# The end of a two-block transformer kernel: the last product in two token blocks, each with its own norm root and store

## The chip, the cores and the metric

The kernel runs on one core of one Trainium2 chip. The metric is the device time of one execution in microseconds (us), lower is better. Before the change the median of three runs is 1117.45 us (1116.27 to 1118.85).

The engines are TensorE (PE, matmuls; PEld is its weight load), VectorE (DVE), ScalarE (ACT), GpSimd (POOL) and SyncE (SP, which issues most of the DMAs). Each works through its own list of instructions in order; semaphores tie the lists together.

## The reference, cut to what matters

The whole computation is two blocks of a language model on 256 tokens of 1024 features, in float32. Only its last step matters for the change: the feed-forward product of the second block, added to the residual x with a factor of one half, and then a norm over the features of each token.

```python
def rmsnorm_2(x, g):
    x32 = x.astype(jnp.float32)
    y = x32 * lax.rsqrt(jnp.mean(x32 * x32, axis=-1, keepdims=True) + RMS_EPS)
    return (y * g.astype(jnp.float32)).astype(x.dtype)

def swiglu(h, w_gate, w_up, w_down):
    return (jax.nn.silu(h @ w_gate) * (h @ w_up)) @ w_down
...
x = x + 0.5 * swiglu(...)            # w_down: 2816 x 1024
out = rmsnorm_2(x, final_norm)
```

Written out for one token: out = x * r * g, where r is one root per token, and g is the row of 1024 norm weights, the same for all tokens.

## The kernel before, in words

All weights come from DRAM in 358 units of at most 128 x 1024 numbers, in one fixed order that the function `order` writes out. Every engine walks through the same plan (`run`) and does its own part of each entry. For each unit SyncE fetches it into one of four raw buffers, ScalarE rounds it to the short float format of the matmul (line 1271, tile whi), VectorE subtracts this from the raw number (line 1610, tile wlo), and TensorE multiplies: upper with upper, upper with lower, lower with upper, three matmuls where one would be with full precision.

The 256 tokens are two blocks of 128, called t = 0 and t = 1. The residual `x` lies in SBUF as 128 tokens x 2 blocks x 1024 features. A product of kind "a" puts tokens on the partitions: for every 128 rows of the weight it does three matmuls for block 0 into one PSUM bank and three for block 1 into another (lines 828 to 836), each with 512 columns of the weight moving.

The last two products are `f2dn0` and `f2dn1`: the columns 0 to 511 and 512 to 1023 of the down projection, 11 units each, two row groups of 128 per unit. After a unit's last matmul the signal `used` rises (line 853). When `f2dn0` is done, `out_sum` on VectorE adds half of each bank to x (line 1746), and during `f2dn1` the task `end_first` does what can be done for its columns: ScalarE sums their squares, one block after the other (`last_sums(0)`, lines 1554 to 1557, the instruction at 1296), and VectorE multiplies them with the norm's weights into `xrow` (line 2159).

After `f2dn1`, the tail runs: `out_sum` adds for t = 0 and t = 1 (line 1746); ScalarE squares both blocks of the second half (`last_sums(1)`; each square has a read-out of its sum behind it); VectorE adds the four sums in pairs (line 2165); GpSimd takes the power -1/2 of both in two steps (`power`, lines 2215 and 2218); VectorE polishes the root in four small steps (`rstd`, lines 1634 to 1640), each waiting for the one before. One root instruction serves both blocks, as two columns of a small tile. Then ScalarE scales the first half of each block (line 1570) out of `xrow`, and VectorE forms the second half, x times root times weights, in one fused instruction per block (line 2170). Both write `xe`, which lies over the first part of the hidden features, so that they wait for the product's last unit. SyncE stores each block, 512 KB, when both halves are there (line 2405), and waits for both stores.

Block t of the output is 128 rows of 4 KB in DRAM.

Of the kernel before, what the change touches and what calls it, by code (L numbers as in the profile page):

```python
# [18 lines left out]
D = 1024  # L19
# [452 lines left out]
def build(nc, io):  # L472
    with ExitStack() as ctx:
        def sem(name):
            return ctx.enter_context(nc.semaphore(name))
# [178 lines left out]
        def signal(name):  # L654
            signals.append(Signal(sem(name)))
            return signals[-1]
# [16 lines left out]
        end_v, end_a = signal("end_products"), signal("end_scaled")  # L673
        land = {n: Landing(sem("l_" + n)) for n in (
# [12 lines left out]
        def slot(ws, u):  # L687
            return ws[loaded[u]][u % NSPL]
# [119 lines left out]
        def tensor(q):  # L808
# [3 lines left out]
            def unit(name, j, u):  # L812
# [15 lines left out]
                if kind == "a":  # L828
# [24 lines left out]
                r.then_inc(*used.did(u))  # L853
# [409 lines left out]
        def scalar(q):  # L1263
# [290 lines left out]
            def last_sums(n):  # L1554
                for t in range(2):
                    q.wait_ge(*x_at(7, n, t))
                    square(junk[:, :], x[:, t, 512 * n:512 * n + 512], es[:, 2 * n + t:2 * n + t + 1], "end", n, t)

            def end_first():
                yield  # L1560
                last_sums(0)

            def end():
                last_sums(1)
                er = small("all", 2, "end", "r")
                for t in range(2):
                    q.wait_ge(*root.at("end"))
                    q.wait_ge(*end_v.at("first", t))
                    q.wait_ge(*used.at(ends["f2dn1"]))
                    e.activation(xe[:, t, 0:512], xrow[:, t, :], ACT.Identity,  # L1570
                                 scale=er[:, t:t + 1]).then_inc(*end_a.did(t))
# [31 lines left out]
        def vector(q):  # L1603
# [573 lines left out]
            for n in range(2):  # L2177
# [10 lines left out]
                ended[f"f2dn{n}"] = lambda n=n: out_sum(7, f"f2dn{n}", n, 0.5)  # L2188
                ended[f"mkv{n}"] = lambda n=n: kept(f"mkv{n}", ckT[:, 4 * n:4 * n + 4, :])
            for h in range(4):  # L2190
                ended[f"cq{h}"] = lambda h=h: kept(f"cq{h}", cqT[:, 2 * h:2 * h + 2, :], 1.0 / 16, 1)
# [18 lines left out]
        def gpsimd(q):  # L2210
# [77 lines left out]
        def sync(q):  # L2288
# [112 lines left out]
            def end():  # L2401
                for t in range(2):
# [92 lines left out]
```

## Time and profile before

| | us |
|---|---|
| median of three runs (lowest, highest) | 1117.45 (1116.27, 1118.85) |
| the profiled execution's own time | 1115.4 |
| its span, first to last instruction | 1113.5 |
| TensorE busy | 1094.2 (98%) |
| VectorE busy | 718.2 (64%) |
| ScalarE busy | 554.9 (50%) |
| GpSimd busy | 23.7 (2%) |
| from the last matmul's end (1103.86) to the end of the span | 9.7 |

The span is what the trace covers; the execution's own time is longer by 1.9 us, for what lies around the first and the last instruction. All moments in this text are microseconds from the start of the span. A row of a list of instructions reads: start, duration, engine, line of the kernel, operation, tile written <- tiles read, how many, and in brackets how long the engine had been idle and who released it. A row of two instructions (x2) has the time from the first's start to the last's end. Durations of neighbouring instructions on one engine overlap by some hundredths, as the next one begins while the one before leaves its pipeline.

### The profile page before, as it was taken

To read this page: it belongs to the slowest core of one execution; us is meant where nothing else is said; L and a number is where in the kernel's file an instruction comes from. 1 tells how busy PE (TensorE), PEld (TensorE's weight loads), DVE (VectorE), ACT (ScalarE), POOL (GpSimd) and SP (SyncE) were. 2 spreads that over 40 slices of the span, in tenths; PEclk is the share of its full clock that TensorE was granted. 3 is DMA by queue.
4 is the path that set the end of the run, shared out by engine and by line. 5 is a ranking of instruction groups with operands and counts; after the bars stand their busy time and mean duration, and the time that the engine had idled before them with its cause. 6 is when DMAs were issued, how large, how long until landed. Compare 5 with 4: busy or idle time off the path is not lost.

```text
span 1113.5 us, 18220 instructions
## 1 busy us (share of the span) xinstructions
PE 1094.2 (98%) x7562; PEld 985.0 (88%) x7562; DVE 718.2 (64%) x1074; ACT 554.9 (50%) x836; POOL 23.7 (2%) x43
## 2 busy tenths in 40 slices
PE   8999999999999999999999999999999999999996
PEld 7898878789999988899998889887788989999985
DVE  5687665867666645656666555667677657666653
ACT  5643574546444444544444445545745446445442
POOL 0000400000000000000000000000000000000000
PEclk9999999999999999999999999999999999999998
DMA  7654545565665755666676568433365445665661
GB/s 270 219 172 153 178 161 190 207 208 165 196 193 188 225 193 185 201 241 213 238 263 217 169 204 282 136 103 126 120 240 171 151 131 190 192 200 187 207 200 56
DMA packets 63245, 210.00 MB, mean 189 GB/s; under 512 B 7387, under 2 KB 14731, under 8 KB 62268
## 3 DMA queue, kind: packets, MB, share of 16 engines
q1 hardware_dynamic: 62876, 208.75, 56.5%
q8 instruction: 60, 0.98, 0.4%
q14 instruction: 21, 0.17, 0.1%
q10 hardware_dynamic: 288, 0.10, 0.0%
HBM read 205.39 MB, written 5.26 MB: 189 GB/s over the span
## 4 chain that ended last, share of the span: by engine, by line
PE 84%; DVE 7%; ACT 3%; issue 3%; DMA 2%; POOL 1%; SPq 0%; DVEq 0%; POOLq 0%; ACTq 0%
PE ps L842 13%; PE ps L844 13%; PE ps L845 13%; PE ps L834 12%; PE ps L836 12%; PE ps L835 12%; DMA raw<-in_wflat 2%; DVE wlo L1610 2%; PE ps L863 1%; PE ps L999 1%; ACT whi L1271 1%; PE ps L910 1%; PE ps L985 1%; PE ps L1195 1%; PE ps L1214 1%
## 5 line engine op out<-in xcount | busy, mean ns | idle before, releaser
L842 PE MATMUL ps<-hT_hi,whi_b 128*128 128x256 f32 x1376 | 383.1, 278 | 1.8 <-DVE wlo_b L1610 1.8
L845 PE MATMUL ps<-hT_lo,whi_b 128*128 128x256 f32 x1376 | 380.7, 277 | 0.0
L844 PE MATMUL ps<-hT_hi,wlo_b 128*128 128x256 f32 x1376 | 380.7, 277 | 0.0
L1610 DVE TENSOR_TENSOR wlo<-raw,whi 128x1024 fp32r<-128x1024 f32 x176 | 212.6, 1224 | 114.7 <-ACT whi L1271 114.2
L1610 DVE TENSOR_TENSOR wlo_b<-raw,whi_b 128x1024 fp32r<-128x1024 f32 (+1 forms) x182 | 217.1, 1212 | 106.1 <-ACT whi_b L1271 105.8
L842 PEld LDWEIGHTS ps<-hT_hi,whi_b 128*128 128x128 f32 x1376 | 258.4, 188 | 5.1 <-issue 4.0
L844 PEld LDWEIGHTS ps<-hT_hi,wlo_b 128*128 128x128 f32 x1376 | 258.4, 188 | 0.3
L845 PEld LDWEIGHTS ps<-hT_lo,whi_b 128*128 128x128 f32 x1376 | 258.4, 188 | 0.0
L1271 ACT ACTIVATE whi<-raw 128x1024 fp32r<-128x1024 f32 x176 | 181.7, 1056 | 113.1 <-PE ps L836 86.3
L1271 ACT ACTIVATE whi_b<-raw 128x1024 fp32r<-128x1024 f32 (+1 forms) x182 | 182.8, 1042 | 33.3 <-PE ps L836 15.4
L834 PE MATMUL ps<-whi,hT_hi 128*128 128x512 f32 (+1 forms) x256 | 102.1, 399 | 4.0 <-DVE wlo L1610 4.0
L834 PE MATMUL ps<-whi,f_hid_hi 128*128 128x512 f32 x264 | 103.0, 390 | 0.0
L835 PE MATMUL ps<-wlo,f_hid_hi 128*128 128x512 f32 x264 | 102.9, 390 | 0.0
L836 PE MATMUL ps<-whi,f_hid_lo 128*128 128x512 f32 x264 | 102.8, 390 | 0.0
L835 PE MATMUL ps<-wlo,hT_hi 128*128 128x512 f32 (+1 forms) x256 | 98.4, 384 | 0.0
L836 PE MATMUL ps<-whi,hT_lo 128*128 128x512 f32 (+1 forms) x256 | 98.3, 384 | 0.0
L1341 ACT ACTIVATE f_sg<-f_sg 128x512 f32<-128x512 f32 x33 | 20.9, 633 | 123.7 <-DVE f_sg L1757 123.7
L834 PEld LDWEIGHTS ps<-whi,hT_hi 128*128 128x128 f32 x256 | 48.1, 188 | 17.8 <-issue 4.8
L836 PEld LDWEIGHTS ps<-whi,f_hid_lo 128*128 128x128 f32 x264 | 49.6, 188 | 10.3
L834 PEld LDWEIGHTS ps<-whi,f_hid_hi 128*128 128x128 f32 x264 | 49.6, 188 | 10.2
L835 PEld LDWEIGHTS ps<-wlo,f_hid_hi 128*128 128x128 f32 x264 | 49.6, 188 | 10.1
L836 PEld LDWEIGHTS ps<-whi,hT_lo 128*128 128x128 f32 x256 | 48.1, 188 | 9.8
(324 smaller groups left out, 1263.5 us busy)
## 6 DMA issues: line engine op xcount, KB each, us to landing
raw<-in_wflat SPq DMA_DIRECT2D x356, 512.0 KB, 3.9
wide<-scratch SPq DMA_DIRECT2D x1, 2048.0 KB, 11.2
m_w<-in_cmp_k_w SPq DMA_DIRECT2D x4, 512.0 KB, 5.9
m_w<-in_cmp_v_w SPq DMA_DIRECT2D x4, 512.0 KB, 6.7
m_alibi<-in_c_alibi SPq DMA_DIRECT2D x1, 1536.0 KB, 7.3
m_xT<-in_xT SPq DMA_DIRECT2D x4, 256.0 KB, 6.0
x<-in_x SPq DMA_DIRECT2D x2, 512.0 KB, 9.0
m_memT<-in_memT SPq DMA_DIRECT2D x1, 1024.0 KB, 5.7
```

What stands on the lines that cost most here:

```text
L834: e.matmul(o, xh, hi[:, k, :], start=first and k == 0, stop=False)
L835: e.matmul(o, xh, lo[:, k, :], start=False, stop=False)
L836: r = e.matmul(o, xl, hi[:, k, :], start=False, stop=last and k == kt - 1)
L842: e.matmul(o, hi[:, k, c], xs.h(k0 + k), start=first and k == 0 and f % 2 == 0, stop=False, skip_group_check=True)
L844: e.matmul(o, lo[:, k, c], xs.h(k0 + k), start=False, stop=False, skip_group_check=True)
L845: r = e.matmul(o, hi[:, k, c], xs.l(k0 + k), start=False, stop=last and k == kt - 1, skip_group_check=True)
L863: r = e.transpose(s[:, 256 * i + 128 * t:256 * i + 128 * t + 128], src(t)[:, 128 * (f + i):128 * (f + i) + 128], ident)
L910: r = e.matmul(ss[par][:, 128 * i:128 * i + 128], kk, qq, start=True, stop=True)
L985: r = e.transpose(s[:, 128 * i:128 * i + 128], Ps[qb][:, h, 128 * k:128 * k + 128], ident)
L1271: e.activation(slot(whi, u)[:, 0:k * n], raw[u % NRAW][:, 0:k * n], ACT.Copy).then_inc(*w_hi.did(u))
L1341: e.activation(b, b, ACT.Silu).then_inc(*silu.did(i, c))
L1610: e.tensor_tensor(slot(wlo, u)[:, 0:k * n], r, h.bitcast(F32), ALU.subtract).then_inc(*w_lo.did(u))
```

## The change

Four things, all at the end of the kernel.

In the last two units of `f2dn1` TensorE's matmuls are put in another order: all of block 0 of the last but one unit; then, with the last unit, all of its block 0 (and a new signal `half_done`), then block 1 of the last but one unit, then block 1 of the last. The matmuls themselves and their number stay, 24 in two units.

VectorE no longer adds both blocks with `out_sum` but in an order written out by hand in `end`: block 0 is added on `half_done`, block 1 when the last unit is done. The second half of each block is multiplied with the norm's weights right after its add (`weighed`, a product of two SBUF tiles), and later scaled in place by the root (`scaled`), two instructions instead of the fused one.

Each block has its own sum of squares, power and root; all small instructions on them exist twice, with one column each.

SyncE stores block 0 whole, as before, when it is ready. Block 1 is stored in two halves of 256 KB: columns 512 to 1023 by SyncE, columns 0 to 511 by ScalarE, which issues the DMA itself after its last scaling.

```diff
--- before.py
+++ after.py
@@ tensor
-                if kind == "a":
+                if name == "f2dn1" and j >= len(ids) - 2:
+                    last_units(j, len(ids) - 1, u, kt, n, k0, out, xs)
+                elif kind == "a":
...
-                r.then_inc(*used.did(u))
+                if name != "f2dn1" or j < len(ids) - 2:
+                    r.then_inc(*used.did(u))
+
+            def last_units(j, last, u, kt, n, k0, out, xs):
+
+                def of(v, kv, t):
+                    h = slot(whi, v)[:, 0:kt * n].rearrange("p (k n) -> p k n", n=n)
+                    l = slot(wlo, v)[:, 0:kt * n].rearrange("p (k n) -> p k n", n=n)
+                    for k in range(kt):
+                        o = out[t][:, 0:n]
+                        xh = xs.h(kv + k)[:, t * 128:t * 128 + 128]
+                        xl = xs.l(kv + k)[:, t * 128:t * 128 + 128]
+                        e.matmul(o, xh, h[:, k, :], start=False, stop=False)
+                        e.matmul(o, xh, l[:, k, :], start=False, stop=False)
+                        r = e.matmul(o, xl, h[:, k, :], start=False, stop=v == u and j == last and k == kt - 1)
+                    return r
+
+                r = of(u, k0, 0)
+                if j == last:
+                    r.then_inc(*half_done.did())
+                    of(u - 1, k0 - kt, 1).then_inc(*used.did(u - 1))
+                    of(u, k0, 1).then_inc(*used.did(u))
@@ scalar
             def end():
-                last_sums(1)
-                er = small("all", 2, "end", "r")
                 for t in range(2):
-                    q.wait_ge(*root.at("end"))
+                    last_square(1, t)
+                for t in range(2):
+                    q.wait_ge(*root.at("end", t))
                     q.wait_ge(*end_v.at("first", t))
-                    q.wait_ge(*used.at(ends["f2dn1"]))
+                    q.wait_ge(*used.at(chunks["f2dn1"][-3]))
                     e.activation(xe[:, t, 0:512], xrow[:, t, :], ACT.Identity,
-                                 scale=er[:, t:t + 1]).then_inc(*end_a.did(t))
+                                 scale=small("all", 1, "end", "r", t)).then_inc(*end_a.did(t))
+                q.wait_ge(*end_a.at(1))
+                e.dma_start(io["out"].rearrange("a (k p) d -> p (a k) d", p=128)[:, 1, 0:512], xe[:, 1, 0:512]).then_inc(s_out, 16)
@@ vector
             def end():
-                es, e2, er = (small("all", n, "end", w) for n, w in ((4, "ss"), (2, "s2"), (2, "r")))
-                for n in range(2):
-                    q.wait_ge(*squared.at("end", n, 1))
-                e.tensor_tensor(e2, es[:, 0:2], es[:, 2:4], ALU.add).then_inc(*sums.did("end"))
-                rstd(er, 2, "all", "end")
-                q.wait_ge(*root.at("end"))
-                q.wait_ge(*used.at(ends["f2dn1"]))
-                for t in range(2):
-                    e.scalar_tensor_tensor(out=xe[:, t, 512:1024], in0=x[:, t, 512:1024], scalar=er[:, t:t + 1],
-                                           in1=row[:, 512:1024], op0=ALU.mult, op1=ALU.mult).then_inc(*end_v.did("second", t))
+                es = small("all", 4, "end", "ss")
+
+                def added(t):
+                    xx = x[:, t, 512:1024]
+                    q.wait_ge(*(used.at(ends["f2dn1"]) if t else half_done.at()))
+                    e.scalar_tensor_tensor(out=xx, in0=ps.tile("f2dn1", t)[:, :], scalar=0.5, in1=xx, op0=ALU.mult,
+                                           op1=ALU.add).then_inc(*ps.emptied("f2dn1", t))
+
+                def weighed(t):
+                    q.wait_ge(*ps.out("f2dn1", t))
+                    q.wait_ge(*used.at(chunks["f2dn1"][-3]))
+                    e.tensor_tensor(xe[:, t, 512:1024], x[:, t, 512:1024], row[:, 512:1024],
+                                    ALU.mult).then_inc(*end_v.did("weighed", t))
+
+                def sum_of_squares(t):
+                    q.wait_ge(*squared.at("end", 1, t))
+                    e.tensor_tensor(small("all", 1, "end", "s2", t), es[:, t:t + 1], es[:, 2 + t:3 + t],
+                                    ALU.add).then_inc(*sums.did("end", t))
+
+                def scaled(t):
+                    q.wait_ge(*root.at("end", t))
+                    q.wait_ge(*end_v.at("weighed", t))
+                    e.tensor_scalar(xe[:, t, 512:1024], xe[:, t, 512:1024], small("all", 1, "end", "r", t), None,
+                                    ALU.mult).then_inc(*end_v.did("second", t))
+
+                added(0)
+                weighed(0)
+                sum_of_squares(0)
+                added(1)
+                rstd(small("all", 1, "end", "r", 0), 1, "all", "end", 0)
+                sum_of_squares(1)
+                weighed(1)
+                scaled(0)
+                rstd(small("all", 1, "end", "r", 1), 1, "all", "end", 1)
+                scaled(1)
@@ gpsimd
             def end():
-                q.wait_ge(*sums.at("end"))
-                power(small("all", 2, "end", "r"), small("all", 2, "end", "s2"), 2, 1.0 / D, "all", "end")
+                for t in range(2):
+                    q.wait_ge(*sums.at("end", t))
+                    power(small("all", 1, "end", "r", t), small("all", 1, "end", "s2", t), 1, 1.0 / D, "all", "end", t)
@@ sync
             def end():
-                for t in range(2):
-                    q.wait_ge(*end_a.at(t))
-                    q.wait_ge(*end_v.at("second", t))
-                    e.dma_start(oo[:, t, :], xe[:, t, :]).then_inc(s_out, 16)
-                q.wait_ge(s_out, 32)
+                q.wait_ge(*end_a.at(0))
+                q.wait_ge(*end_v.at("second", 0))
+                e.dma_start(oo[:, 0, :], xe[:, 0, :]).then_inc(s_out, 16)
+                q.wait_ge(*end_v.at("second", 1))
+                e.dma_start(oo[:, 1, 512:1024], xe[:, 1, 512:1024]).then_inc(s_out, 16)
+                q.wait_ge(s_out, 48)
```

## Rows read from the trace of the kernel before

**Rows 1.** The page: TensorE's busy time; the chain that ended last, by engine.

```profile
PE 1094.2 (98%) x7562; PEld 985.0 (88%) x7562; DVE 718.2 (64%) x1074; ACT 554.9 (50%) x836; POOL 23.7 (2%) x43
...
PE 84%; DVE 7%; ACT 3%; issue 3%; DMA 2%; POOL 1%; SPq 0%; DVEq 0%; POOLq 0%; ACTq 0%
```

**Rows 2.** TensorE's list at the end: start, duration, line (ten starts apart).

```profile
1101.20 0.39 PE L835 MATMUL ps<-wlo,f_hid_hi 128*128 128x512 f32 x1
...
1103.47 0.39 PE L836 MATMUL ps<-whi,f_hid_lo 128*128 128x512 f32 x1
```

**Rows 3.** All engines in order of time behind the last matmul.

```profile
1103.89 1.29 DVE L1746 SCALAR_TENSOR_TENSOR x<-ps,x 128x512 f32<-128x512 f32 x2 [8.50 <-PE ps L836]
1104.62 0.63 ACT L1296 ACTIVATE junk<-x 128x512 f32<-128x512 f32 x1 [10.48 <-DVE x L1746]
...
1105.43 0.63 ACT L1296 ACTIVATE junk<-x 128x512 f32<-128x512 f32 x1
1105.97 0.19 ACT L1296 ACTIVATION_READ_ACCUMULATOR junk<-x 128x1 f32 x1
1106.26 0.16 DVE L2165 TENSOR_TENSOR sm<-sm 128x2 f32<-128x2 f32 x1 [1.07 <-ACT junk L1296]
1106.51 0.19 POOL L2215 TENSOR_SCALAR sm<-sm 128x2 f32<-128x2 f32 x1 [176.13 <-DVE sm L2165]
1106.78 0.69 POOL L2218 TENSOR_TENSOR sm<-sm,expo 128x2 f32<-128x2 f32 x1
1107.51 0.16 DVE L1634 TENSOR_TENSOR sm<-sm 128x2 f32<-128x2 f32 x1 [1.09 <-POOL sm L2218]
...
1108.30 1.34 ACT L1570 ACTIVATE f_xe<-f_xrow,sm 128x512 f32<-128x512 f32 x2 [2.14 <-DVE sm L1640]
1108.30 1.42 DVE L2170 SCALAR_TENSOR_TENSOR f_xe<-x,sm,row 128x512 f32<-128x512 f32 x2
1109.18 0.96 SPq L2405 DMA_DIRECT2D out<-f_xe  x2
```

**Rows 4.** The two stores: issues, landing, and DMA traffic in 40 slices of 1109 to 1113.5.

```profile
L2405 SPq DMA_DIRECT2D out<-f_xe x2: 343/344/344, 1109.2 to 1109.8; - x2
...
DMA to landing us min/median/max: 2.6/3.0/3.3
...
GB/s 0 0 0 0 0 0 0 0 0 473 364 437 400 364 473 328 400 510 291 510 364 328 510 364 473 364 364 473 328 400 473 291 37 0 0 0 0 0 0 0
```

**Rows 5.** Lines 2159 and 2170: count, shortest/median/longest in ns, first and last start.

```profile
L2159 DVE TENSOR_TENSOR f_xrow<-x,row x2: 687/688/690, 1077.4 to 1078.0; 128x512 f32<-128x512 f32 x2
...
L2170 DVE SCALAR_TENSOR_TENSOR f_xe<-x,sm,row x2: 747/750/753, 1108.3 to 1109.0; 128x512 f32<-128x512 f32 x2
```

**Rows 6.** VectorE and GpSimd around 214.6 us, and GpSimd's line 2215 as a whole.

```profile
214.53 0.16 DVE L1646 TENSOR_TENSOR stat<-stat 128x2 f32<-128x2 f32 x1
214.60 1.23 DVE L1610 TENSOR_TENSOR wlo<-raw,whi 128x1024 fp32r<-128x1024 f32 x1
...
214.78 1.10 POOL L2215 TENSOR_SCALAR sm<-stat 128x2 f32<-128x2 f32 x1 [75.95 <-DVE stat L1646]
...
L2215 POOL TENSOR_SCALAR sm<-stat x7: 191/191/1096, 21.5 to 929.4; 128x2 f32<-128x2 f32 x7
```

**Rows 7.** VectorE and GpSimd around 136 us.

```profile
135.89 2.35 DVE L1610 TENSOR_TENSOR wlo<-raw,whi 128x1024 fp32r<-128x1024 f32 x2
...
136.12 2.20 POOL L2272 TENSOR_TENSOR m_pp<-sm,m_pu 128x16 f32<-128x16 f32 x1 [10.32 <-DVE m_pp L1866]
```

**Rows 8.** Two VectorE lines with a scalar from memory, input in SBUF and in PSUM.

```profile
L1883 DVE TENSOR_SCALAR m_fx<-m_gfT,cols x1: 333/333/333, 673.5 to 673.5; 8x256 f32<-8x256 f32 x1
...
L1777 DVE TENSOR_SCALAR m_lmn<-ps,cols x2: 474/478/483, 41.5 to 41.9; 128x256 f32<-128x256 f32 x2
```

**Rows 9.** The first 40 us: DMA traffic in 40 slices; a load issued by ScalarE.

```profile
GB/s 0 27 143 202 370 379 410 406 418 422 416 406 406 391 392 413 406 406 410 369 102 25 65 0 0 25 258 287 184 348 385 360 324 287 164 16 0 0 78 344
...
cst<-in_c_cst ACTq DMA_DIRECT2D x1, 64.0 KB, 5.4
```

More of the change, by code:

```diff
@@ L673, in build @@
         end_v, end_a = signal("end_products"), signal("end_scaled")
+        half_done = signal("last_product_first_tokens")
         land = {n: Landing(sem("l_" + n)) for n in (
@@ L1552, in scalar, with last_square @@
             es = small("all", 4, "end", "ss")
-            def last_sums(n):
-                for t in range(2):
-                    q.wait_ge(*x_at(7, n, t))
-                    square(junk[:, :], x[:, t, 512 * n:512 * n + 512], es[:, 2 * n + t:2 * n + t + 1], "end", n, t)
+            def last_square(n, t):
+                q.wait_ge(*x_at(7, n, t))
+                square(junk[:, :], x[:, t, 512 * n:512 * n + 512], es[:, 2 * n + t:2 * n + t + 1], "end", n, t)
             def end_first():
                 yield
-                last_sums(0)
+                for t in range(2):
+                    last_square(0, t)
             def end():
-                last_sums(1)
-                er = small("all", 2, "end", "r")
                 for t in range(2):
-                    q.wait_ge(*root.at("end"))
+                    last_square(1, t)
+                for t in range(2):
+                    q.wait_ge(*root.at("end", t))
                     q.wait_ge(*end_v.at("first", t))
-                    q.wait_ge(*used.at(ends["f2dn1"]))
+                    q.wait_ge(*used.at(chunks["f2dn1"][-3]))
                     e.activation(xe[:, t, 0:512], xrow[:, t, :], ACT.Identity,
-                                 scale=er[:, t:t + 1]).then_inc(*end_a.did(t))
+                                 scale=small("all", 1, "end", "r", t)).then_inc(*end_a.did(t))
+                q.wait_ge(*end_a.at(1))
+                e.dma_start(io["out"].rearrange("a (k p) d -> p (a k) d", p=128)[:, 1, 0:512], xe[:, 1, 0:512]).then_inc(s_out, 16)
             for name, out, in_ in (("cols", cols[:, :], io["cols"]), ("ident", cst[:, 0:128], io["c_cst"][:, 0:128])):
@@ L2187, in vector @@
                 ended[f"co{n}"] = lambda n=n: out_sum(6, f"co{n}", n, 1.0)
-                ended[f"f2dn{n}"] = lambda n=n: out_sum(7, f"f2dn{n}", n, 0.5)
                 ended[f"mkv{n}"] = lambda n=n: kept(f"mkv{n}", ckT[:, 4 * n:4 * n + 4, :])
+            ended["f2dn0"] = lambda: out_sum(7, "f2dn0", 0, 0.5)
             for h in range(4):
@@ L2277, in end @@
             def end():
-                q.wait_ge(*sums.at("end"))
-                power(small("all", 2, "end", "r"), small("all", 2, "end", "s2"), 2, 1.0 / D, "all", "end")
+                for t in range(2):
+                    q.wait_ge(*sums.at("end", t))
+                    power(small("all", 1, "end", "r", t), small("all", 1, "end", "s2", t), 1, 1.0 / D, "all", "end", t)
             e.memset(expo[:, :], -0.5).then_inc(*expo_set.did())
@@ L2401, in end @@
             def end():
-                for t in range(2):
-                    q.wait_ge(*end_a.at(t))
-                    q.wait_ge(*end_v.at("second", t))
-                    e.dma_start(oo[:, t, :], xe[:, t, :]).then_inc(s_out, 16)
-                q.wait_ge(s_out, 32)
+                q.wait_ge(*end_a.at(0))
[4 more added lines that the diff above has]
+                q.wait_ge(s_out, 48)
             xin = io["x"].rearrange("a (k p) d -> p (a k) d", p=128)
```

## The prediction

> **What bounds the kernel now.** I read the page's busy times first: TensorE is busy for 1094.2 of 1113.5 us, 98% [rows 1]. The chain of waits gives it only 84%, with VectorE at 7% and ScalarE at 3% [rows 1]; so anything outside the matmuls counts only where TensorE waits, or after its last matmul. The change touches nothing ahead of the last product's last two units, so next comes TensorE's own list: matmuls start 0.227 us apart (ten starts between 1101.20 and 1103.47) without a gap, and the last ends at 1103.86 [rows 2]. The rest of the span, 9.7 us, is the tail. The list of all engines over it shows a row of single steps, each released by the one before [rows 3]: two adds on VectorE from 1103.89; two sums of squares on ScalarE from 1104.62, the second starting 0.81 after the first and ending at 1106.16; VectorE's sum at 1106.26; GpSimd's two steps from 1106.51 to 1107.47; four small VectorE steps from 1107.51; the scalings from 1108.30, two on each of two engines, VectorE's done at 1109.72; SyncE's issues at 1109.18 and 1109.80. Last comes the DMA view: data moves from 1110.01 for 2.6 us at about 400 GB/s without a hole, 1 MB in all, and the stores land 2.6 and 3.3 us after their issue [rows 4]. From the last data (1112.6) to the end of the span, 0.9 us. So the tail has two limits: a serial chain up to the first issue, and then the transfer of 1 MB.
>
> **TensorE, the order by blocks.** The last two units have 24 matmuls before and after, in the same shapes; the weights and features of both units are there, as the lists show no wait. Token block 0 gets its 12 first, so it is ready 12 x 0.227 = 2.72 us before the end, at 1101.15. Cost on TensorE: nothing; at worst one 0.23 us step if changing bank order costs something, which the stretch of rows 2 (three matmuls on one block, three on the other) does not suggest. The last matmul still ends at 1103.86.
>
> **Block 0, hidden.** Add from 1101.17 (0.70), square and its read-out from 1101.90 to 1102.63 (0.73, as 1105.43 to 1106.16 [rows 3]), VectorE's product with the norm's weights beside it (0.69 [rows 5]), sum at 1102.73, GpSimd's 0.96 us from 1102.98 to 1103.94. VectorE's order puts block 1's add next; it waits for the last matmul and nothing of block 0 is late for it: there is 1.0 us of room. Only block 0's four root steps and its scaling come after.
>
> **Block 1, on the path.** Add 1103.89 to 1104.59 and square from 1104.62 to 1105.35, as block 0's run in the trace of before. On VectorE, block 0's root (four steps, 0.79 us from the first's start to the next work, from 1107.51 to 1108.30 [rows 3]) starts at 1104.5 behind the add and is through by 1105.3. Block 1's sum then starts at 1105.45, where before it had to wait for the second square until 1106.26: **0.81 us gained**. Without disturbance GpSimd would run from 1105.70 to 1106.66.
>
> **What takes it back.** Right behind this sum VectorE has block 1's product with the weights (two operands in SBUF) and block 0's scaling. Two stretches of the trace show this meeting. At 214.53 VectorE does just such a sum and 0.07 later starts a subtraction of two SBUF tiles; GpSimd's step, 0.19 us at the median of its line, takes 1.10 and ends 0.05 after the subtraction (214.60 + 1.23) [rows 6]. At 136.12 a GpSimd step takes 2.20 us and ends 0.08 after the second of two such VectorE instructions that stood back to back (135.89 + 2.35) [rows 7]. Here: product 1105.52 to 1106.21; block 0's scaling starts some 0.08 before that ends. The trace has no scaling of this form at this size. From below it is the 8x256 one with a scalar from memory, 0.333 us at half the elements; from above the fused one that it replaces, 0.750 [rows 5, 8]. Since the same form out of PSUM takes 0.478 for 256 elements and the SBUF one 0.333, it runs at about double rate; 0.145 us more per 256 elements gives 0.47 to 0.48. So 1106.13 to 1106.60. If both hold GpSimd back, as at 136.12, its first step ends at 1106.68, its power runs 1106.76 to 1107.45 and block 1's root starts at 1107.49. If only the product does, as at 214.60, the first step ends at 1106.26 and the power at 1107.03, 0.42 us sooner. Should GpSimd get in between the two, its power holds the scaling back instead and the root starts no earlier than about 1107.5 either, since it is queued behind the scaling. I take 1107.49: the nearest row is the one with two instructions back to back. The final scalings of block 1 then start 0.79 later, at 1108.28, against 1108.30 before. So the 0.81 us shrinks to **0.02**.
>
> The Trainium skill speaks against the change at this very place (SBUF — State Buffer, section "Who interferes with whom"): a VectorE instruction with two SBUF inputs contends with a GpSimd instruction that reads SBUF, one fully blocks, and a tensor-scalar in a two-port mode contends too. The first half agrees with the 1.10 us row; that the scaling holds GpSimd too no row here shows. By the rule the gain is the 1.6 us of the sum below; without its second half, 2.0.
>
> **The last scalings and stores.** Only one scaling per engine is left. VectorE's ends at 1108.28 + 0.47 = 1108.75, and SyncE issues 0.13 later (as 1109.05 to 1109.18), at 1108.88. ScalarE's ends at 1108.99 (0.71: two in 1.34 with an overlap of 0.09), and ScalarE itself issues the other half at about 1109.1. Block 0's 512 KB store, whose scalings end at 1106.11 on ScalarE (queued behind block 1's square) and 1106.60 on VectorE, is issued at 1106.73; its data runs from 1107.56 to 1108.9 and is out of the way. Block 1's 512 KB starts 0.83 after the issue (1109.18 to 1110.01), at 1109.71, and needs 1.3 us. The two halves of it have pieces of 2 KB instead of 4; in the first 40 us loads of both lengths move together at 406 to 422 GB/s [rows 9], so I add nothing. Data ends at 1111.0, the span 0.9 later at 1111.9.
>
> **Sum.** First issue of the last pair 0.30 us earlier (0.02 from the chain, 0.28 from the shorter scaling), half of the 2.6 us of data already gone: 1.3. Together 1.6 us, span 1113.5 to 1111.9. The profiled execution took 1115.4, which is 2.05 below the median 1117.45 though within 0.9 of the lowest run; its 1.9 us around the span stays. Its time becomes 1113.8, and the median **1115.8**.
>
> **Rivals.** (a) GpSimd is not held back: its power ends at 1106.66, root from 1106.70 (behind the scaling of block 0), final scalings at 1107.49, data from 1108.92, end 1111.1: 2.4 us gained, 1115.05. For it: the median first step takes 0.19 us [rows 6]; against it: the one in rows 6 that met such a VectorE instruction did not. With only the product in the way it is 2.0 us, 1115.45. (b) The halves do not get cheaper: a 256 KB store lands no sooner than the 512 KB one that moved alone, 2.6 us after issue. Then 1109.1 + 2.6 + 0.4 = 1112.1, 1.4 gained; and if the shared engines make it 3.3, 0.7 gained, 1116.75. For it: half of such a time is fixed; against it: data today moves at the full 400. (c) **The other side:** the store issued by ScalarE is slow. Its queue has been used twice, at the start, and there 64 KB took 5.4 us to land [rows 9]. With 5.4 the last landing is at 1114.5 and the span ends at 1114.9: 1.4 us slower, 1118.85. The point from which it decides: 4.0 us from issue to landing (1113.1 - 1109.1). Against it: that load ran among traffic of up to 422 GB/s, and here the store has only its other half beside it. (d) The early half is not early, as its signal comes only with the whole product. Then VectorE's sum for block 0, which stands ahead of block 1's add, holds this until about 1105.6, 1.7 us late, and nothing is gained: 1117.5. Against it: 12 whole matmuls lie between.
>
> **Chances and range.** Forecast, both instructions in the way: 0.60. (a) 0.20, both forms together. (b) 0.10. (c) 0.05. (d) 0.05. The shown runs differ by 2.6 us, so a median of few runs can be off by some 0.8; about 0.2%, 2.2 us, is what a measurement can tell from no change. The forecast of 1.6 passes that only with such an error or a smaller cost of the meeting (2 times in 10 of its share); of (a) over half does. That is 0.12 + 0.11, and 0.04 for a saving that none of the cases names: 0.27 faster, 0.06 slower (mostly (c)), and 0.67 within. The range goes from (a) less an error, 1114.1, to (b) and (d) with little error, 1117.3.
>
> **What would show it.** TensorE's last end at the same place and block 0's add at 1101.2; the sum of block 1 1.6 us after the last matmul; GpSimd's step behind it at about 1.0 us instead of 0.19, or its power stretched; final scalings 4.4 us after the last matmul; block 0's data over before block 1's begins, and ScalarE's store landing about 2 us after issue. The forecast is wrong if GpSimd's step stays at 0.19 with the power at 0.69, if the scaling takes near 0.75, or if the last landing is ScalarE's by over 3 us.

## The result and the profile after

| | before | after |
|---|---|---|
| median of ten runs each, us | 1116.62 | 1113.31 (1111.61 to 1114.56) |
| ratio, with its 95% interval | | 0.9972 (0.9962 to 0.9982) |
| the profiled execution's own time / span | 1115.4 / 1113.5 | 1112.42 / 1110.6 |
| last matmul's end in the span | 1103.86 | 1103.09 |
| from there to the end of the span (the tail) | 9.66 | 7.50 |
| the same comparison made again later (11 runs of the changed kernel, 35 of before) | 1115.86 | 1113.33, ratio 0.9982 (0.9973 to 0.9991) |

The change makes the kernel faster by 3.1 us in the first comparison (2.0 to 4.2) and by 2.0 in the second (1.0 to 3.0). The tail became 2.16 us shorter. The predicted 1115.8 missed the measured 1113.31, which also lies below the predicted range (1114.1 to 1117.3).

The list of all engines in the changed kernel, from block 0's add to the stores (start, duration, engine, line):

```profile
1100.41 0.69 DVE L2193 SCALAR_TENSOR_TENSOR x<-ps,x 128x512 f32<-128x512 f32 x1 [5.78 <-PE ps L870]
...
1102.14 0.19 POOL L2266 TENSOR_SCALAR sm<-sm 128x1 f32<-128x1 f32 x1 [172.53 <-DVE sm L2204]
1102.41 0.55 POOL L2269 TENSOR_TENSOR sm<-sm,expo 128x1 f32<-128x1 f32 x1
...
1103.13 0.69 DVE L2193 SCALAR_TENSOR_TENSOR x<-ps,x 128x512 f32<-128x512 f32 x1 [1.08 <-PE ps L870]
...
1103.85 0.63 ACT L1320 ACTIVATE junk<-x 128x512 f32<-128x512 f32 x1 [1.99 <-DVE x L2193]
...
1104.61 0.16 DVE L2204 TENSOR_TENSOR sm<-sm 128x1 f32<-128x1 f32 x1
1104.69 0.68 DVE L2199 TENSOR_TENSOR f_xe<-x,row 128x512 f32<-128x512 f32 x1
1104.86 0.57 POOL L2266 TENSOR_SCALAR sm<-sm 128x1 f32<-128x1 f32 x1 [1.89 <-DVE sm L2204]
1105.29 0.48 DVE L2210 TENSOR_SCALAR f_xe<-f_xe,sm 128x512 f32<-128x512 f32 x1
1105.51 0.67 POOL L2269 TENSOR_TENSOR sm<-sm,expo 128x1 f32<-128x1 f32 x1
1105.86 0.34 SPq L2456 DMA_DIRECT2D out<-f_xe  x1
...
1106.98 0.72 ACT L1594 ACTIVATE f_xe<-f_xrow,sm 128x512 f32<-128x512 f32 x1 [1.76 <-DVE sm L1666]
1106.98 0.49 DVE L2210 TENSOR_SCALAR f_xe<-f_xe,sm 128x512 f32<-128x512 f32 x1
1107.49 0.34 SPq L2458 DMA_DIRECT2D out<-f_xe  x1
1107.73 0.35 ACTq L1597 DMA_DIRECT2D out<-f_xe  x1
```

Counted from the last matmul (1103.09), against [rows 3] counted from 1103.86: block 0's add is at -2.68, 2.72 us ahead of block 1's. Block 1's sum stands at 1.52 instead of 2.40. GpSimd's first step right behind it takes 0.57 us instead of 0.19 and ends at 1105.43, 0.06 after VectorE's product, which began 0.17 us earlier. The power with one column takes 0.55 us for block 0 and 0.67 for block 1, beside the scaling; it was 0.69 with two. The last scalings start at 3.89 instead of 4.44.

The stores, DMA traffic of the changed kernel in 40 slices of 1105 to 1110.6 us, and the landing of the three:

```profile
GB/s 0 0 0 0 0 0 59 0 0 0 0 0 410 410 380 410 468 410 293 439 439 88 0 88 263 424 424 366 395 381 366 410 380 234 15 0 0 0 0 0
...
DMA to landing us min/median/max: 2.0/2.5/2.6
```

In place of one stretch of data of 2.6 us [rows 4] there are two with a gap: block 0's 512 KB are through when block 1's begin. The two stores of 256 KB land 2.0 us (SyncE's) and 2.5 us (ScalarE's) after their issue.

### The profile page after: what moved, and what is told of

It reads as the page before. It is cut to its first block, busy times and chain, and to the rows that moved or that the text cites. A ratio compares the mean times of both kernels' runs of the same rounds, so it can differ in the third digit from the quotient of the medians.

```text
span 1110.6 us, 18232 instructions
## 1 busy us (share of the span) xinstructions
PE 1095.1 (99%) x7562; PEld 985.8 (89%) x7562; DVE 719.5 (65%) x1081; ACT 555.1 (50%) x836; POOL 24.9 (2%) x45
## 4 chain that ended last, share of the span: by engine, by line
PE 84%; DVE 6%; ACT 4%; issue 3%; DMA 2%; POOL 1%; SPq 0%; POOLq 0%; DVEq 0%; ACTq 0%
PE ps L845 13%; PE ps L848 13%; PE ps L847 13%; PE ps L837 12%; PE ps L839 12%; PE ps L838 12%; DMA raw<-in_wflat 2%; DVE wlo L1636 1%; PE ps L887 1%; ACT whi L1295 1%; PE ps L1023 1%; PE ps L934 1%; ACT m_Pb L1445 1%; PE ps L1009 1%; PE ps L1219 1%
## 5 line engine op out<-in xcount | busy, mean ns | idle before, releaser
L837 PE MATMUL ps<-whi,f_hid_hi 128*128 128x512 f32 x256 | 99.7, 389 | 0.0
L838 PE MATMUL ps<-wlo,f_hid_hi 128*128 128x512 f32 x256 | 99.6, 389 | 0.0
L839 PE MATMUL ps<-whi,f_hid_lo 128*128 128x512 f32 x256 | 99.6, 389 | 0.0
```

What stands on the lines that cost most here:

```text
L837: e.matmul(o, xh, hi[:, k, :], start=first and k == 0, stop=False)
L838: e.matmul(o, xh, lo[:, k, :], start=False, stop=False)
L839: r = e.matmul(o, xl, hi[:, k, :], start=False, stop=last and k == kt - 1)
```

## The experiments

Every comparison below is with the kernel before on the same chip; "tail" is the time from the last matmul's end to the end of the span in the profile.

### What stands beside GpSimd's steps

Eight root computations were put in a row into the tail of the kernel before, with other VectorE work behind each sum (in the code, shortened: `tt` is a product of two SBUF tiles, `pt` one of a PSUM and an SBUF tile, `ts` a scaling, `stt` the fused add):

```diff
+ for i, (n, work) in enumerate(forms):      # (2,()) (1,()) tt pt ts stt tt+ts ts+ts
+     e.tensor_tensor(s2[i], es[:, 0:n], es[:, 2:2 + n], ALU.add).then_inc(*sums.did("forms", i))
+     for what in work:
+         if what == "tt": e.tensor_tensor(o, x[:, 0, 512:1024], row[:, 512:1024], ALU.mult)
+         elif what == "pt": e.tensor_tensor(o, bank, row[:, 512:1024], ALU.mult)
+         elif what == "ts": e.tensor_scalar(o, x[:, 0, 512:1024], one, None, ALU.mult)
+         else: e.scalar_tensor_tensor(out=o, in0=bank, scalar=0.5, in1=x[:, 0, 512:1024], op0=ALU.mult, op1=ALU.add)
+     rstd(...)
```

> The kernel before with eight more small root computations in a row in its tail, each a sum on VectorE, GpSimd's two steps and VectorE's four; right behind each sum VectorE does other work, in eight kinds: none (two columns), none (one column), a product of two SBUF tiles 128x512, a product of a PSUM bank and an SBUF tile, a scaling of an SBUF tile by a scalar from memory, the fused add with one PSUM operand, product and scaling back to back, two scalings back to back. What they write is used nowhere, so the output stays as it is. Theory A, two engines meet at a shared read path to SBUF: GpSimd's first step is 0.19 us with none and with the two forms that read PSUM, and about 0.6 with the product of two SBUF tiles, ending 0.05 to 0.08 after it; power 0.69 with two columns and 0.55 with one. With product and scaling back to back the first step ends behind the product alone (0.6) and the power is stretched by at most 0.12. Rival, any VectorE work holds GpSimd back: 0.6 with every kind. Forecast of the prediction, that a scaling behind the product holds the first step too: first step about 1.0.

The list of VectorE and GpSimd in that kernel:

```profile
1106.68 0.19 POOL L2243 TENSOR_SCALAR f_sm_forms<-f_sm_forms 128x1 f32<-128x1 f32 x1 [1.08 <-DVE f_sm_forms L2180]
1106.95 0.55 POOL L2246 TENSOR_TENSOR f_sm_forms<-f_sm_forms,expo 128x1 f32<-128x1 f32 x1
...
1108.38 0.68 DVE L2184 TENSOR_TENSOR f_beside<-x,row 128x512 f32<-128x512 f32 x1
1108.56 0.56 POOL L2243 TENSOR_SCALAR f_sm_forms<-f_sm_forms 128x2 f32<-128x2 f32 x1 [1.05 <-DVE f_sm_forms L2180]
1109.20 0.70 POOL L2246 TENSOR_TENSOR f_sm_forms<-f_sm_forms,expo 128x2 f32<-128x2 f32 x1
...
1110.81 0.68 DVE L2186 TENSOR_TENSOR f_beside<-ps,row 128x512 f32<-128x512 f32 x1
1110.98 0.19 POOL L2243 TENSOR_SCALAR f_sm_forms<-f_sm_forms 128x2 f32<-128x2 f32 x1 [1.08 <-DVE f_sm_forms L2180]
...
1112.86 0.48 DVE L2188 TENSOR_SCALAR f_beside<-x,f_sm_forms 128x512 f32<-128x512 f32 x1
1113.04 0.36 POOL L2243 TENSOR_SCALAR f_sm_forms<-f_sm_forms 128x2 f32<-128x2 f32 x1 [1.08 <-DVE f_sm_forms L2180]
...
1115.08 0.68 DVE L2190 SCALAR_TENSOR_TENSOR f_beside<-ps,x 128x512 f32<-128x512 f32 x1
1115.25 0.19 POOL L2243 TENSOR_SCALAR f_sm_forms<-f_sm_forms 128x2 f32<-128x2 f32 x1 [1.08 <-DVE f_sm_forms L2180]
...
1117.13 0.69 DVE L2184 TENSOR_TENSOR f_beside<-x,row 128x512 f32<-128x512 f32 x1
1117.30 0.56 POOL L2243 TENSOR_SCALAR f_sm_forms<-f_sm_forms 128x2 f32<-128x2 f32 x1 [1.08 <-DVE f_sm_forms L2180]
1117.73 0.48 DVE L2188 TENSOR_SCALAR f_beside<-x,f_sm_forms 128x512 f32<-128x512 f32 x1
1117.95 0.82 POOL L2246 TENSOR_TENSOR f_sm_forms<-f_sm_forms,expo 128x2 f32<-128x2 f32 x1
```

A product of two SBUF tiles holds GpSimd's step to its own end (0.56 us instead of 0.19), and so does a scaling out of SBUF (0.36); the same product with one operand in PSUM doesn't (0.19), nor does the fused add (0.19 too). So it is not VectorE's being busy. This agrees with the Trainium skill (SBUF — State Buffer, "Who interferes with whom"): two SBUF inputs, or a tensor-scalar in a two-port mode, contend with a GpSimd instruction that reads SBUF. With product and scaling back to back the step ends behind the product, and the power behind it goes from 0.70 to 0.82; with two scalings back to back it is 0.36 and 0.81. The forecast's assumption that product and scaling both hold the first step (1.0 us) is refuted for this pair.

The assumption had been read off a row where a GpSimd instruction waited for two VectorE instructions [rows 7]. A second kernel of this kind asked what made that one different: GpSimd's instruction or VectorE's second.

> The kernel before with eight more small root computations in its tail, as in the first kernel of forms. Behind the sum VectorE does: two products of SBUF tiles, three of them; then, where GpSimd's first instruction is one more, a product of two small SBUF tiles, as in the row of 136 us: nothing, one product, two, product and scaling, two scalings; last, with the usual first step, scaling and product. What they write is used nowhere. Open is why a GpSimd instruction waited for two VectorE instructions in a row at 136 us (2.20 us) but for one only in the changed kernel. Theory A1, it depends on the GpSimd instruction's operands: the usual first step waits 0.56 in all cases, the product of two tiles waits for both (about 1.2). Theory A2, it depends on VectorE's second instruction (two SBUF operands hold it, a scaling does not): two products hold either kind for about 1.2, three for 1.8. Theory A3, one always gets in between: 0.56 in all cases, and the row of 136 us had another cause.

Two products of SBUF tiles back to back, with the usual first step; then the same with a product of two small tiles as GpSimd's first instruction:

```profile
1104.97 1.29 DVE L2184 TENSOR_TENSOR f_beside<-x,row 128x512 f32<-128x512 f32 x2
1105.14 0.56 POOL L2243 TENSOR_SCALAR f_sm_forms<-f_sm_forms 128x2 f32<-128x2 f32 x1 [176.26 <-DVE f_sm_forms L2180]
1105.79 1.02 POOL L2246 TENSOR_TENSOR f_sm_forms<-f_sm_forms,expo 128x2 f32<-128x2 f32 x1
...
1115.62 0.58 POOL L2310 TENSOR_TENSOR f_sm_forms<-f_sm_forms,expo 128x2 f32<-128x2 f32 x1 [1.07 <-DVE f_sm_forms L2180]
1116.26 0.53 POOL L2243 TENSOR_SCALAR f_sm_forms<-f_sm_forms 128x2 f32<-128x2 f32 x1
```

In all six cases with VectorE instructions back to back, one GpSimd instruction gets in between two of them, and the next, where the following one still runs, takes longer (the power 1.02 instead of 0.69 in the first). In these cases neither the operands of GpSimd's instruction nor those of VectorE's second decide it, and three products gave the same 0.56 and 1.02 as two.

The row of 136 us [rows 7] is the first of four instructions of its line. It takes 2.20 us in twelve of the thirteen profiles. In the thirteenth, of the same program as before, the four take 1.06, 1.19, 0.21 and 0.21 us: there too one got in between. The line as a whole, in before and in this copy (count, shortest/median/longest in ns):

```profile
L2272 POOL TENSOR_TENSOR m_pp<-sm,m_pu x4: 207/208/2198, 136.1 to 138.6; 128x16 f32<-128x16 f32 x4
```

```profile
L2272 POOL TENSOR_TENSOR m_pp<-sm,m_pu x4: 209/636/1191, 135.4 to 137.7; 128x16 f32<-128x16 f32 x4
```

So the same instructions can go either way, and what they are does not settle it alone. What does is open; VectorE's instructions there are twice as long and GpSimd's tile is 16 columns wide, neither of which was tried. For the tail the answer is enough.

### The weights in PSUM: the meeting taken away

```diff
...
+                e.tensor_copy(ps.tile("row3")[:, :], row[:, 512:1024]).then_inc(*end_v.did("row"))   # during f2dn1
...
-                    e.tensor_tensor(xe[:, t, 512:1024], x[:, t, 512:1024], row[:, 512:1024],
+                    e.tensor_tensor(xe[:, t, 512:1024], x[:, t, 512:1024], ps.tile("row3")[:, :],
```

> The changed kernel, but the second half of the norm's weights is copied into an idle PSUM bank during the last product, and VectorE's product with them reads it from there: one SBUF operand instead of two. Theory A, shared read path: GpSimd's first step behind block 1's sum is back at 0.19 us (0.57 in the changed kernel), so everything behind it comes 0.3 to 0.4 us sooner, the last scalings 3.5 us after the last matmul (3.88), span about 7.1 us after it (7.5). Rival, VectorE's being busy is what counts: the step stays at 0.57 and nothing moves.

> The kernel with half of the norm's weights in a PSUM bank once more, with what the tail gives: 7.16 us behind the last matmul, 2.5 less than before, ratio 0.9978 (0.9967 to 0.9989). If the ratio is 0.9985 or above again, the 0.34 us over the changed kernel are there in the trace only.

From the profile of the first of the two (last matmul's end at 1103.38):

```profile
1104.97 0.68 DVE L2204 TENSOR_TENSOR f_xe<-x,ps 128x512 f32<-128x512 f32 x1
1105.14 0.19 POOL L2271 TENSOR_SCALAR sm<-sm 128x1 f32<-128x1 f32 x1 [1.89 <-DVE sm L2209]
1105.42 0.67 POOL L2274 TENSOR_TENSOR sm<-sm,expo 128x1 f32<-128x1 f32 x1
1105.57 0.48 DVE L2215 TENSOR_SCALAR f_xe<-f_xe,sm 128x512 f32<-128x512 f32 x1
...
1106.90 0.49 DVE L2215 TENSOR_SCALAR f_xe<-f_xe,sm 128x512 f32<-128x512 f32 x1
```

With the product exactly where it was, only its operand moved, the step is at 0.19 us and everything behind it 0.37 sooner (last scalings at 3.52). The tail is 7.16 us in both profiles, 0.34 less than the changed kernel's. The ratios are 0.9981 (0.9969 to 0.9992) and 0.9975 (0.9965 to 0.9985), the medians 1113.13 and 1113.29: faster than before. The medians do not separate it from the changed kernel (1113.33 in the repeat, 1113.31 at first), so the 0.34 us are shown by the traces only.

### The block order undone

The last two units in the order of before, the signal for block 0 behind its last matmul; all else as changed.

```diff
-                r = of(u, k0, 0)
-                if j == last:
-                    r.then_inc(*half_done.did())
-                    of(u - 1, k0 - kt, 1).then_inc(*used.did(u - 1))
-                    of(u, k0, 1).then_inc(*used.did(u))
+                for k in range(kt):
+                    for t in range(2):
+                        ...
+                        if j == last and k == kt - 1 and t == 0:
+                            r.then_inc(*half_done.did())
+                r.then_inc(*used.did(u))
```

> The changed kernel, but the last two units are multiplied in the order of before; the signal for block 0 comes with its last matmul, 0.68 us before the last of all. Theory A, the early half hides a square, a product and a root: block 1's add starts 0.9 to 1.0 us after the last matmul instead of 0.03, its sum at 2.8 us instead of 1.5, and the span ends 1.2 us later than in the changed kernel, about 8.7 us after the last matmul (before: 9.65). Rival, what the change brings lies in the two stores alone: within 0.3 us of the changed kernel. The rest of the difference between the two medians, 3.3 us, of which the tail shows 2.15, lies ahead of the tail in neither theory: then this kernel's last matmul ends anywhere between 1103.0 and 1104.0.

Its last matmul ended at 1105.46:

```profile
1104.82 0.69 DVE L2202 SCALAR_TENSOR_TENSOR x<-ps,x 128x512 f32<-128x512 f32 x1 [7.82 <-PE ps L883]
...
1106.30 0.16 DVE L2213 TENSOR_TENSOR sm<-sm 128x1 f32<-128x1 f32 x1
1106.38 0.68 DVE L2202 SCALAR_TENSOR_TENSOR x<-ps,x 128x512 f32<-128x512 f32 x1
```

Block 1's add starts 0.92 us behind the last matmul instead of 0.04, since VectorE's order has block 0's sum ahead of it. The tail is 8.58 us, 1.08 longer than the changed kernel's (1.2 expected). Ratio 0.9994 (0.9982 to 1.0006). By the tails, the early half is worth about half of the gain; the ratio alone does not tell this kernel from the one before. The last matmul was expected between 1103.0 and 1104.0 and came 1.5 us later than that; the section on the miss comes back to it.

### One root for both blocks

```diff
-                sum_of_squares(0)
                 added(1)
-                rstd(small("all", 1, "end", "r", 0), 1, "all", "end", 0)
-                sum_of_squares(1)
                 weighed(1)
+                for t in range(2):
+                    q.wait_ge(*squared.at("end", 1, t))
+                e.tensor_tensor(small("all", 2, "end", "s2"), es[:, 0:2], es[:, 2:4], ALU.add).then_inc(*sums.did("end"))
+                rstd(small("all", 2, "end", "r"), 2, "all", "end")
                 scaled(0)
-                rstd(small("all", 1, "end", "r", 1), 1, "all", "end", 1)
                 scaled(1)
...
```

> The changed kernel, but with one root for both blocks again (two columns): VectorE adds and multiplies by the weights block 0 early and block 1 at once after the last matmul, waits for block 1's square, then one root, then two scalings on each engine. Block order, the early square, the weights and the split store stay. Theory A: GpSimd's first step is 0.19 us since the product is over before it (sum at 1.5, power to 2.7), the scalings start 3.5 us after the last matmul, sooner than the changed kernel's 3.9, but there are two per engine and 1 MB to move from 5.2: span 8.6 to 8.7 us after the last matmul, 1.1 to 1.2 later than the changed kernel. Rival, own roots bring nothing as the hidden square is the whole gain: within 0.4 us of the changed kernel.

Its last matmul ended at 1105.03:

```profile
1106.87 0.19 POOL L2261 TENSOR_SCALAR sm<-sm 128x2 f32<-128x2 f32 x1 [175.32 <-DVE sm L2214]
...
1108.66 1.33 ACT L1594 ACTIVATE f_xe<-f_xrow,sm 128x512 f32<-128x512 f32 x2 [2.15 <-DVE sm L1666]
```

The scalings start at 3.63, sooner than the changed kernel's 3.89, as no product stands in GpSimd's way. Yet the tail is 8.95, 1.45 longer (0.3 more than expected): the second scaling is ScalarE's at 4.26, and the first store is issued at 4.52, so that all of the 1 MB is still to be moved then. Ratio 0.9998 (0.9988 to 1.0009), so here too it is the tails that show the difference. What own roots are worth is that block 0 is stored while block 1 waits for its root.

### Block 1 stored whole

```diff
-                q.wait_ge(*end_a.at(1))
-                e.dma_start(...out[:, 1, 0:512], xe[:, 1, 0:512]).then_inc(s_out, 16)      # ScalarE
...
+                q.wait_ge(*end_a.at(1))                                                   # SyncE
                 q.wait_ge(*end_v.at("second", 1))
-                e.dma_start(oo[:, 1, 512:1024], xe[:, 1, 512:1024]).then_inc(s_out, 16)
+                e.dma_start(oo[:, 1, :], xe[:, 1, :]).then_inc(s_out, 16)
```

> The changed kernel, but block 1 is stored whole by SyncE when both of its halves are scaled. Theory A, the chain up to the last issue and then 1 MB less what is already gone sets the end: the last issue comes about 0.1 us after ScalarE's last scaling (7.83 - 3.10 = 4.7 us after the last matmul), data 0.8 later for 1.3 us, so the span ends 0.3 us later than in the changed kernel, 7.8 us after the last matmul instead of 7.5. Rival, the halves in two queues bring the main part of the gain: over 0.8 us later. Against the kernel before still faster, 0.997 to 0.999.

The one issue comes 4.64 us behind the last matmul, when ScalarE's came in the changed kernel; the tail is 7.67, 0.17 longer (0.3 expected). Ratio 0.9987 (0.9976 to 0.9997). The split into two queues is a small part.

### Before against itself, and the change once more

> The kernel before against itself. Both theories: ratio 1.000 with an interval of about 0.001 to either side, which says what a comparison of this size can tell. Theory A (what the median of the changed kernel has beyond its tail is spread of the part ahead of the last matmul): the last matmul ends anywhere from 1101.9 to 1105.5, as in the six profiles so far, not at one place. Rival (the change also shortens the part ahead of the tail, by 1 us): it ends above 1104, a us later than in a profile of the changed kernel of the same call.

> The changed kernel once more. Theory A, the gain is that of the tail alone, 2.15 us: ratio 0.9981, between 0.9970 and 0.9992, tail 7.5 us again. Rival, there is a further us ahead of the tail: 0.9972 again.

Before against its own copy gave 0.9995 (0.9984 to 1.0006), tail 9.67 against 9.66; the changed kernel 0.9982, tail 7.50 again. The last matmul ended at 1102.68 in the copy of before and at 1102.96 in the changed kernel, so this pair shows nothing shorter ahead of the tail; single profiles differ there by up to 3.6 us, so it is no proof. Where the two first profiles differ is at the start. GpSimd's first root step in the kernel before, in its copy, and in the changed kernel:

```profile
21.46 0.19 POOL L2215 TENSOR_SCALAR sm<-stat 128x2 f32<-128x2 f32 x1 [20.64 <-DVE stat L1646]
```

```profile
20.74 0.19 POOL L2215 TENSOR_SCALAR sm<-stat 128x2 f32<-128x2 f32 x1 [19.92 <-DVE stat L1646]
```

```profile
20.69 0.19 POOL L2266 TENSOR_SCALAR sm<-stat 128x2 f32<-128x2 f32 x1 [19.86 <-DVE stat L1672]
```

The profile of before shown ahead of the prediction was 0.7 us late by 21 us, and kept that to the end. Its copy, the same program, was not.

### ScalarE scales block 0's second half

On top of the weights in PSUM, so that no VectorE instruction meets the power either.

```diff
+                    if t == 0:
+                        q.wait_ge(*end_v.at("weighed", 0))
+                        e.activation(xe[:, 0, 512:1024], xe[:, 0, 512:1024], ACT.Identity,
+                                     scale=small("all", 1, "end", "r", 0)).then_inc(*end_a.did("second"))
...
-                scaled(0)
...
-                q.wait_ge(*end_a.at(0))                  # SyncE, ahead of block 0's store
-                q.wait_ge(*end_v.at("second", 0))
+                q.wait_ge(*end_a.at("second"))
```

> The kernel with half of the norm's weights in a PSUM bank, and besides ScalarE, idle then, scales the second half of block 0 instead of VectorE. Theory A: nothing on VectorE meets GpSimd's power any more: 0.55 instead of 0.67, last scalings 3.4 us after the last matmul, span 7.05 us after it (7.16, and 7.50 in the changed kernel). Rival, the power of block 1 takes 0.67 whatever lies beside it: no difference to the 7.16.

> The kernel in which ScalarE scales block 0's second half, once more. In its first profile VectorE's last scaling came 0.24 us late and one store landed 3.5 us after its issue instead of 2.0, so that the tail was 8.09 us. If the order of instructions is the cause, both come again and the tail is 8.0 or more; if they were chance of one execution, the tail is 7.0 to 7.1 now and the power again 0.55.

Both profiles gave the same. From the second (last matmul's end at 1102.91), the list, the landing, and the traffic in 40 slices of 1105 to 1111 us:

```profile
1104.95 0.55 POOL L2277 TENSOR_TENSOR sm<-sm,expo 128x1 f32<-128x1 f32 x1
...
1106.31 0.72 ACT L1596 ACTIVATE f_xe<-f_xrow,sm 128x512 f32<-128x512 f32 x1 [0.66 <-DVE sm L1672]
1106.55 0.49 DVE L2219 TENSOR_SCALAR f_xe<-f_xe,sm 128x512 f32<-128x512 f32 x1 [0.28 <-DVE sm L1672]
...
DMA to landing us min/median/max: 2.6/3.1/3.5
...
GB/s 0 0 0 0 0 0 0 0 0 0 273 382 410 437 437 410 410 300 410 164 382 423 382 355 369 382 369 355 260 27 27 27 27 27 0 0 0 0 0 0
...
q14 instruction: 1, 0.01, 0.3%
```

The power is back at 0.55 and ScalarE's last scaling at 3.40, as theory A said. But VectorE's starts 0.24 us behind it, at 3.64 and so 0.12 later than without this edit, though both wait for the same root. And one store lands 3.5 us after its issue: the traffic ends in a stretch at 27 GB/s, about a sixteenth of the full 410, so one of the 16 DMA engines was late. The tail is 8.09 us both times instead of the 7.05 expected.

What made that engine late is open. Queue 14, which reads instructions, has one packet in this stretch, and by the packets' times it lies at 5.32 us behind the last matmul, amid the stores' data; in the changed kernel it is at 2.86, ahead of all data (the slice with 59 GB/s above). But the first stretched packet of data (0.24 us, where the longest in the changed kernel took 0.17) starts 0.95 us ahead of this read, and block 0's store already lands after 3.1 us instead of 2.6. So the read coincides with the lateness and is not shown to cause it; what delayed VectorE was not tried either. The ratios, 0.9981 (0.9970 to 0.9992) and 0.9984 (0.9973 to 0.9994), lie no lower than the changed kernel's.

## Why the prediction missed, step by step

**TensorE and block 0.** As forecast: no cost on TensorE (0.227 us per matmul), block 0's add 2.72 us ahead of block 1's, its chain hidden, block 1's sum at 1.52 behind the last matmul (1.59 forecast).

**The meeting on VectorE and GpSimd.** In the working of the tail this is the step that failed. That VectorE's product would hold GpSimd's first step was right; that the scaling behind it would hold the same step was wrong. I let both hold it, by the row with two instructions back to back [rows 7], and had the last scalings start at 4.42. It was the case that I priced at 0.42 us less, where only the product holds it [rows 6]; the first step took 0.57. The rest is small: block 1's sum came 0.07 sooner, and the power, which I took with two columns' 0.69, was 0.67 (0.55 with one column, and 0.12 for the scaling beside it). Together 0.53: the last scalings start at 3.89. I had also written that a power that gets in between would hold the scaling back; it was the power that grew, and the scaling kept its 0.48. The kernel with the weights in PSUM puts the whole meeting with the product at 0.37 us, not the 0.79 that I charged for product and scaling.

**The last scalings and stores.** As forecast: 0.48 for the scaling (0.47 to 0.48), 0.72 on ScalarE, traffic of block 0 over before block 1's starts, data at the full rate in pieces of 2 KB. From the start of the last scalings to the end of the span it was 3.61 us, forecast 3.6. So the tail, forecast at 8.04, became 7.50 by the step above, and its gain 2.16 instead of 1.6.

**The level.** The larger term of the miss is the one I subtracted from, the median of three runs, 1117.45. The ten of the comparison had 1116.62, and the later ones 1115.38, 1115.86 and 1115.95 (29, 35 and 23 runs, each set on another chip). With the true gain of the tail the forecast from 1117.45 would have been 1115.3, still 2 us above 1113.31; from the three later medians it would have been 1113.2 to 1113.8. So of the miss of 2.5 us some 0.5 is the tail and 1.5 to 2.1 the level. That the three runs stood so high was bad luck, or belonged to their chip, which no run separates. I allowed 0.8 us for it and kept the level of three runs as known. The range was too narrow on its lower side for this reason more than for the mechanism.

A part of the spread has a place in the traces. The last matmul ended between 1101.85 and 1105.46 in the thirteen profiles, of kernels that are nearly the same up to there. In five of them TensorE's granted clock fell in the middle of the work for a few us to the lower of its two levels (0.50, 1.2 GHz instead of 2.4), and the three that ended latest are among the five. Four of the five fell between 699 and 716 us; the fifth, the kernel with one root for both blocks, fell at 23 us, behind a gap of 1.8 us without a matmul. In the kernel with the block order undone, the latest of all, it fell twice. Its first such stretch, and the same 3 us in before (bounds; busy us and instructions of PE, PEld, VectorE, ScalarE and GpSimd; granted clock, DMA share, GB/s):

```profile
699.00:702.00 3.00, 3.00 (x16) 3.00 (x16) 2.89 (x18) 1.04 (x5) 0.00 (x0) 0.50 0.02 7
```

```profile
699.00:702.00 3.00, 3.00 (x34) 2.88 (x33) 1.78 (x17) 0.00 (x0) 0.00 (x0) 1.00 0.25 91
```

Ahead of it TensorE had worked on small matmuls, of 8 and of 64 rows, from 695.56 to 698.63; the same ones ran at 696.81 in before, where the clock stayed. The last matmul ended at 1102.8 on average in the eight profiles without such a stretch, at 1104.3 in the four with one, at 1105.46 with two: about 1.4 us for each, an estimate from these few. It fits that within one program the time goes with this clock: of the 87 later executions of before, those with a granted clock of 0.994 over the whole (9) took 1117.7 us on average and those with 0.998 (10) took 1114.2. All this lies ahead of what the change touches.

**The rivals.** (a), in its form with the product alone, is what happened. (b) did not happen for SyncE's half, which landed in 2.0 us. ScalarE's, the last, took 2.5, which hardly tells (b), with 2.6, from my own sum, with 2.4 (span's end 1111.9, less 0.4 and 1109.1); my list of signs had "about 2" for it. (c) did not happen: ScalarE's store landed 2.5 us after its issue, far from the 4.0 where it would have decided. (d) did not, but its price for the wait was right in kind: with the early half undone and the signal 0.68 us ahead of the last matmul, block 1's add came 0.92 us late, together 1.6 of the 1.7 worked out for a signal at the very end.

## What to carry to other kernels

In a tail of single steps, look at what each engine does in the moment another one's small step is released: a product of two SBUF tiles beside a GpSimd step cost 0.37 us, and nothing with one operand in PSUM. Storing the first part of the output while the last part waits for its root was worth more than the shorter chain (1.45 us with own roots, 1.08 with the early half; the two overlap). And before subtracting a gain of 2 us from a level, ask how well three runs know that level: here they stood 0.8 to 2.1 us above the medians of 10 to 35 runs.

## What the runs showed of the hardware that was not expected

- A waiting GpSimd instruction got in between two VectorE instructions back to back in all six cases made for it: first step 0.56, then the power 1.02 instead of 0.69, the same with three. One place of the kernel before does it otherwise in twelve of thirteen profiles (2.20 us through two) and so in one (1.06, then 1.19); why is open.
- GpSimd's power costs by the column: 0.55 us for one, 0.69 to 0.70 for two.
- A scaling beside that power adds 0.12 us to it, also where the power had started 0.15 us before the scaling (the weights in PSUM), and the scaling keeps its 0.48.
- Moving one scaling from VectorE to ScalarE went with an instruction read amid the stores' data and one late DMA engine in both profiles; the tail grew by 0.93 us (7.16 to 8.09) although ScalarE's last scaling came 0.12 sooner. The cause is open.
- Kernels with nearly the same work ahead of the tail met no, one or two stretches at the lower granted clock in the middle of it: five of thirteen profiles had one or two, and the last matmul came about 1.4 us later for each (estimate).
